# Feed-forward of a two-layer block: the first input block as seven products of halves, tile 0's products of two blocks ahead, weight sums two blocks ahead

## The chip, the cores and the metric

One core of a Trainium2 chip (trn2) runs the whole program in one launch. The metric is device time in microseconds; what is compared is the median of several runs. A profile records one execution and shows its span, from the first instruction to the last.

## The reference, cut to what matters

Two blocks follow each other. The first (attention, an mLSTM mixer and a layer of picked experts) is untouched here. The second has two layers, each with a mixer and this feed-forward, on 256 tokens with 1024 features in float32:

```python
def causal_dwconv(x, w): ...            # width 3, per column

def conv_glu_ffn(h, ffn_w_in, ffn_conv_w, ffn_conv_b, ffn_w_out):
    u = causal_dwconv(h @ ffn_w_in, ffn_conv_w) + ffn_conv_b
    gate, up = jnp.split(u, 2, axis=-1)         # 2816 columns each
    return (jax.nn.gelu(gate, approximate=True) * up) @ ffn_w_out

x = x + rms_norm(mix, norm_post_mix[l])
h = rms_norm(x, norm_pre_ffn[l])
f = conv_glu_ffn(h, ...)
x = x + rms_norm(f, norm_post_ffn[l])
```

## The kernel before

The tokens lie in two tiles of 128. `HN2` holds the normed rows; TensorE transposes them (`transposed`, eight matmuls a tile), ScalarE copies the result to `XTP`, [128, 8, 256], four of the eight k-tiles at a time (`turned`, one copy per half). The input matrix is worked through in 11 blocks (`FBLK`) of 256 gate and 256 up columns, 2 MB each, which SyncE loads into four ring slots.

Blocks 1 to 10 are computed after Winograd's form of Strassen's scheme: the tokens are halved into tile 0 and tile 1, the k-tiles into 0 to 3 and 4 to 7, the columns into gate and up, and seven products of halves take the place of eight. A product (`products`) is eight matmuls of 128x128 with four accumulations each. VectorE makes what goes in and comes out: `token_sums` the four sums of token halves once a layer (`ASUM`); `weight_sums(b)` the sums t1, t2, t4 in `TB` and one in place in the ring (four passes over 128x1024); `column_sums(b)` seven additions over 128x256 that turn the products in PSUM into the block's columns `CB`. ScalarE copies the products that are used more than once from PSUM (`CP1`, `CP5`). Block 0 alone is computed plainly: 64 matmuls, tile 0 first, then tile 1, read straight from PSUM.

Then, per block: ScalarE applies the first tap and the bias (`YG`), VectorE the two other taps (`convolved`, twice), ScalarE the gelu, VectorE the gated product (`gated_products`). The output matrix follows on TensorE with a scheme of the same kind (`plain_products`, `added_up`).

Each engine runs its own list in order, and counting semaphores join them. TensorE writes to four PSUM banks in turn (`bank_d`): before the k-th bank is written, k - 4 reads must have been counted in `d_free`, which VectorE or ScalarE raises when it has read a bank. A block uses four banks: products 1 and 2 (need only the block's own weights and tile 0), then 5 and 3, then 6 and 7, then 4. `d_full` counts the finished banks.

VectorE's order in a layer: norm of the mixer's output for tile 0 (`post_norm(0)`, `pre_norm(0)`), the same for tile 1, `token_sums`, `weight_sums(1)`; then for b from 0 to 9: `column_sums(b)` and `weight_sums(b + 1)` unless b is 0, `convolved(b, 0)`, `convolved(b, 1)`, `gated_products(b)`. After the norm of tile 0's rows it waits in `post_norm(1)` for ScalarE's sums of squares.

The lines by which the rows are followed: L859 transposes, L1768 ScalarE's copies of transposed tiles, L1279 block 0's matmuls, L908 `products`, L1313 output products; on VectorE L2363 the start of `post_norm`, L2357 the normed rows, L2580 to L2585 `token_sums`, L2893 to L2898 `weight_sums`, L2869 to L2881 `column_sums`, L2935 `convolved`, L2949 `gated_products`. L895, L896 are TensorE's, L1809 ScalarE's in the expert stage of the first block.

Of the kernel before, what the change touches and what calls it, by code (L numbers as in the profile page):

```python
# [22 lines left out]
ALU = mybir.AluOpType  # L23
# [3 lines left out]
P = 128  # L27
D = 1024
KT = D // P
SEQ, CTX = 256, 256  # L30
# [93 lines left out]
def program(nc, a, out):  # L124
    with ExitStack() as ctx:
# [169 lines left out]
        TB = [v(at_, 3, 4, 2 * P) for at_ in (BASE + 2048, C0 + 8192)]  # L295
        ASUM = [v(BASE + 5120, 4, P), v(BASE + 5632, 4, P), v(2048, 4, P, of=XT), v(2560, 4, P, of=XT)]
# [19 lines left out]

        def fast_block(L, b):
            return (FBLK - 1) * L + b - 1
# [118 lines left out]
        def _(pe):  # L437
# [461 lines left out]
            for L in range(DEPTH):  # L899
# [365 lines left out]
                m["ffn"], m["fast"] = [], {}  # L1265
                at["ffn_w"].append(c["w"])

                for b in range(FBLK):
                    w = weights(512)
                    if b == 0:  # L1270
                        o2 = [bank_d(), bank_d()]
                        for i in range(2):
                            if i == 1:
                                transposed(m, 1, 4 * L + 4)
                            pe.wait_ge(a_free, m["turned"])
                            for g in range(2):
                                for wh in range(2):
                                    for k in range(KT):
                                        ins = mm(o2[g][:, wh * SEQ + i * P:wh * SEQ + (i + 1) * P], w[:, k, wh * 256 + g * P:wh * 256 + (g + 1) * P],  # L1279
                                                 XTP[:, k, i * P:(i + 1) * P], start=k == 0, stop=k == KT - 1)  # L1280
                                if i == 1:
                                    ins.then_inc(d_full, 1)
                        m["ffn"] += [c["d"] - 1, c["d"]]
                        pe.wait_ge(a_free, c["a"])
                        m["acc"] = c["a"]
                        acc = [PS[:, 4 + (c["a"] + n) % 4, :] for n in range(4)]
                    if b:
                        made = 4 * fast_block(L, b)
                        t1, t2, t4 = (TB[b % 2][:, n, :, :] for n in range(3))
                        o = bank_d()  # L1290
                        products(o, 0, 0, 0, w, XTP[:, 0:4, 0:P])
                        products(o, 1, 4, 0, w, XTP[:, 4:8, 0:P]).then_inc(d_full, 1)
                        m["fast"][b] = c["d"]
                        o = bank_d()
                        pe.wait_ge(sem("a_sums"), L + 1)
# [3 lines left out]
                        o = bank_d()  # L1299
                        pe.wait_ge(sem("w_sums"), made + 3)  # L1300
                        products(o, 0, 0, 0, t2, ASUM[1])
                        products(o, 1, 0, 256, w, ASUM[2]).then_inc(d_full, 1)
                        o = bank_d()
                        pe.wait_ge(sem("w_sums"), made + 4)
                        products(o, 0, 0, 0, t4, XTP[:, 4:8, P:2 * P]).then_inc(d_full, 1)
                    was_read("d")
# [243 lines left out]
        def _(act):  # L1550
# [259 lines left out]
            for L in range(DEPTH):  # L1810
# [179 lines left out]
                x_squares(1, 4 * L + 6)  # L1990
                turned(1)

                for b in range(FBLK):
                    if b:
                        first = m["fast"][b]
                        act.wait_ge(d_full, first)
                        act.copy(CP1, PS[:, (first - 1) % 4, 0:2 * P].rearrange("p (g t) -> p g t", g=2)).then_inc(sem("fast_copy"), 1)
                        act.wait_ge(d_full, first + 1)
                        act.copy(CP5, PS[:, first % 4, 2 * P:4 * P].rearrange("p (g t) -> p g t", g=2)).then_inc(sem("fast_copy"), 1)
                        act.wait_ge(sem("fast_sums"), fast_block(L, b) + 1)  # L2000
                    for g in range(2):
                        n = 2 * b + g
                        N = 2 * FBLK * L + n
                        if b == 0:
                            act.wait_ge(d_full, m["ffn"][n])
                        if N >= 4:
                            act.wait_ge(sem("gu_ready"), N - 3)
                        for wh in range(2):
                            f = wh * DFF // P + n
                            src = CB[:, g, wh, :] if b else PS[:, (m["ffn"][n] - 1) % 4, wh * SEQ:(wh + 1) * SEQ]  # L2010
# [33 lines left out]
        def _(dve):  # L2044
# [510 lines left out]
            for L in range(DEPTH):  # L2555
# [19 lines left out]
                def token_sums(sums, turned, done):  # L2575
# [4 lines left out]
                    tt(s1, a21, a22, ALU.add)  # L2580
# [274 lines left out]
                post_norm(0, mixed_tile0)  # L2855
                pre_norm(0, 2 * L + 2)
                post_norm(1, mixed_tile1)
                pre_norm(1, 2 * L + 2)

                token_sums(ASUM, m["turned"], sem("a_sums"))  # L2860

                def column_sums(b):

                    copied = 2 * fast_block(L, b)
                    part = "p (g t) -> p g t"
                    o = full()
                    dve.wait_ge(sem("fast_copy"), copied + 1)
                    dve.drain()
                    tt(CB[:, :, 0, 0:P], o[:, 2 * P:4 * P].rearrange(part, g=2), CP1, ALU.add).then_inc(d_free, 1)  # L2869
                    o = full()  # L2870
                    dve.wait_ge(sem("fast_copy"), copied + 2)
                    tt(CP35, o[:, 0:2 * P].rearrange(part, g=2), CP5, ALU.add).then_inc(d_free, 1)
                    o = full()
                    tt(CU2, o[:, 0:2 * P].rearrange(part, g=2), CP1, ALU.add)
                    dve.drain()
                    tt(CU3, o[:, 2 * P:4 * P].rearrange(part, g=2), CU2, ALU.add).then_inc(d_free, 1)
                    tt(CB[:, :, 1, 0:P], CU2, CP35, ALU.add)
                    dve.drain()
                    tt(CB[:, :, 1, P:SEQ], CU3, CP5, ALU.add)
                    o = full()  # L2880
                    tt(CB[:, :, 0, P:SEQ], CU3, o[:, 0:2 * P].rearrange(part, g=2), ALU.subtract).then_inc(d_free, 1)  # L2881
                    dve.drain().then_inc(sem("fast_sums"), 1)  # L2882

                def weight_sums(b):
# [3 lines left out]
                    t1, t2, t4 = (TB[b % 2][:, j, :, :] for j in range(3))  # L2888
# [9 lines left out]
                    tt(t4, t2, b21, ALU.subtract).then_inc(sem("w_sums"), 1)  # L2898

# [25 lines left out]
                def convolved(b, g):  # L2925

                    n = 2 * b + g
                    o = full() if b == 0 else None
                    dve.wait_ge(sem("ffn_tap"), 2 * FBLK * L + n + 1)
                    for s in range(1, 3):  # L2930
                        for wh in range(2):
                            f = wh * DFF // P + n
                            y = YG[:, n % 4, wh, s:SEQ]
                            x = CB[:, g, wh, 0:SEQ - s] if b else o[:, wh * SEQ:(wh + 1) * SEQ - s]
# [3 lines left out]
                    if b == 0:  # L2938
                        ins.then_inc(d_free, 1)
                        dve.drain().then_inc(sem("ffn_conv"), 1)  # L2940
                    else:
                        ins.then_inc(sem("ffn_conv"), 1)
# [9 lines left out]
                for b in range(FBLK - 1):  # L2952
                    if b:
                        column_sums(b)
                        weight_sums(b + 1)
# [86 lines left out]
```

## Time and profile before

| | |
|---|---|
| runs | 1764.49, 1765.11, 1768.34 us; median 1765.11 |
| span of the profiled execution | 1697.5 us |
| TensorE (PE) busy | 1465.2 us, 86% |
| VectorE (DVE) busy | 1274.4 us, 75% |
| ScalarE (ACT) busy | 554.8 us, 33% |
| GpSimd (POOL) busy | 604.5 us, 36% |
| granted TensorE clock, mean | 0.943 |

The profiled execution's own time outside the span is not recorded; the median of the runs stands 67.6 us above its span. The two layers' feed-forward parts lie at 1092 to 1298 us and at 1480 to 1686 us of the span. The busy shares are averages over stages with different limits; the feed-forward part is read by itself below.

### The profile page before, as it was taken

Reading aid. Unit: us, or ns where it says so; the run is one execution under the profiler, and the core shown is the slowest. Engines: PE = TensorE matmul, PEld = TensorE weight load, DVE = VectorE, ACT = ScalarE, POOL = GpSimd, SP = SyncE. Lnnn points to the kernel's source line nnn. Section 1 sums busy time; section 2 is a strip of 40 time slices with the busy share of each in tenths; the row PEclk is TensorE's granted clock in tenths of the full one; section 3 lists DMA queues with packets and bytes.
Section 4 is the critical chain, followed back from the end, with each engine's and each line's share of the span. In section 5 each row is a group of like instructions: output and inputs, shape, how many; then the busy total and the mean of one; then the engine's idle time right before and its main releaser. Section 6 shows DMA issues by size and latency. Waiting matters only on the chain.

```text
span 1697.5 us, 22640 instructions
## 1 busy us (share of the span) xinstructions
PE 1465.2 (86%) x7548; PEld 942.4 (56%) x7548; DVE 1274.4 (75%) x2708; ACT 554.8 (33%) x1549; POOL 604.5 (36%) x611
## 2 busy tenths in 40 slices
PE   7998999896969577646648999999999999999997
PEld 2645574343435122212213797699944797699953
DVE  1687777777777777778877687489986688479985
ACT  2234334443434243323322264222201254322210
POOL 0004036777777777777774002100011002100010
PEclk9999999998989799868768999999999999999999
DMA  9885059999999999999999541275553432085141
GB/s 365 304 289 219 24 218 405 409 409 409 409 403 407 409 403 409 390 398 405 398 405 384 193 147 51 77 259 174 175 181 105 149 116 85 28 296 161 51 156 67
DMA packets 170745, 438.77 MB, mean 258 GB/s; under 512 B 12531, under 2 KB 59027, under 8 KB 170500
## 3 DMA queue, kind: packets, MB, share of 16 engines
q0 software_dynamic: 81824, 299.86, 45.1%
q1 hardware_dynamic: 88806, 137.46, 23.3%
q8 instruction: 61, 1.00, 0.2%
q14 instruction: 54, 0.44, 0.1%
HBM read 436.23 MB, written 1.05 MB: 258 GB/s over the span
## 4 chain that ended last, share of the span: by engine, by line
PE 58%; DMA 12%; POOL 10%; DVE 9%; issue 6%; ACT 2%; DVEq 2%; SPq 1%; ACTq 0%; POOLq 0%
PE psum L908 19%; DMA arena<-in_expert_u,indices 11%; PE psum L1313 7%; POOL arena L1497 5%; POOL arena L1490 4%; PE psum L895 3%; PE psum L914 3%; PE psum L896 3%; PE psum L939 2%; DVE arena L2532 2%; PE psum L701 2%; PE psum L1279 2%; PE psum L584 2%; PE psum L1243 2%; PE psum L681 1%
## 5 line engine op out<-in xcount | busy, mean ns | idle before, releaser
L2532 DVE CUSTOM_DVE_ANT_0 arena<-arena,psum 128x1024 f32<-128x1024 f32 x256 | 312.6, 1221 | 142.5 <-DMA arena<-in_expert_u,indices 121.9
L895 PE MATMUL psum<-arena 128*128 128x512 f32 x380 | 237.9, 712 | 184.7 <-ACT arena L1809 182.9
L1490 POOL DMA_INDIRECT arena<-in_expert_u,indices x256 | 259.6, 1014 | 93.4 <-issue 66.3
L1497 POOL DMA_INDIRECT arena<-in_expert_v,indices x255 | 246.9, 968 | 82.6 <-issue 68.6
L895 PEld LDWEIGHTS psum<-arena 128*128 128x128 f32 x380 | 68.0, 213 | 310.0 <-ACT arena L1809 289.0
L896 PE MATMUL psum<-arena 128*128 128x512 f32 x380 | 221.4, 668 | 0.0
L1432 POOL TENSOR_TENSOR small<-small 128x1 f32<-128x1 f32 (+5 forms) x30 | 32.1, 1070 | 485.4 <-DVE small L2738 191.8
L908 PE MATMUL psum<-activations_T,weight_ring 128*128 128x128 f32 x1664 | 194.5, 275 | 0.0
L908 PEld LDWEIGHTS psum<-activations_T,weight_ring 128*128 128x128 f32 x1664 | 190.3, 192 | 1.0 <-issue 0.8
L1797 ACT ACTIVATE activations_T<-activations_T 128x1 f32<-128x1 f32 x256 | 51.9, 203 | 392.9 <-DVE activations_T L2532 392.7
L896 PEld LDWEIGHTS psum<-arena 128*128 128x128 f32 x380 | 82.0, 216 | 109.7 <-issue 109.7
L1536 POOL DMA_DIRECT2D weight_ring<-in_ffn_w_out x8 | 5.6, 703 | 286.6 <-PE psum L908 265.4
L1313 PE MATMUL psum<-arena 128*128 128x512 f32 x232 | 102.5, 592 | 0.0
L908 PE MATMUL psum<-arena 128*128 128x128 f32 x832 | 98.3, 275 | 0.0
L908 PEld LDWEIGHTS psum<-arena 128*128 128x128 f32 x832 | 95.6, 192 | 0.1
L2394 DVE SCALAR_TENSOR_TENSOR arena<-arena,activations_T 128x1024 f32<-128x1024 f32 x63 | 81.0, 1286 | 5.8
L1809 ACT ACTIVATE arena<-arena,activations_T 128x128 f32<-128x128 f32 x191 | 76.7, 401 | 17.1 <-PE psum L896 4.2
L1801 ACT ACTIVATE activations_T<-activations_T,arena 128x1 f32<-128x1 f32 x256 | 75.5, 295 | 17.9 <-issue 0.4
L1313 PEld LDWEIGHTS psum<-arena 128*128 128x128 f32 x232 | 44.0, 190 | 54.5 <-issue 54.5
L2935 DVE SCALAR_TENSOR_TENSOR arena<-arena,small 128x255 f32<-128x255 f32 (+1 forms) x160 | 68.5, 480 | 3.0
L2015 ACT ACTIVATE arena<-arena 128x256 f32<-128x256 f32 x44 | 18.3, 417 | 141.0 <-DVE arena L2935 138.3
L2011 ACT ACTIVATE arena<-arena,small 128x256 f32<-128x256 f32 x80 | 41.5, 590 | 69.0 <-DVEq L2882 69.0
(499 smaller groups left out, 2478.3 us busy)
## 6 DMA issues: line engine op xcount, KB each, us to landing
weight_ring<-in_ffn_w_in SPq DMA_DIRECT2D x44, 1024.0 KB, 7.7
weight_ring<-in_w_in SPq DMA_DIRECT2D x14, 2048.0 KB, 9.2
weight_ring<-in_w_ada SPq DMA_DIRECT2D x8, 2048.0 KB, 11.2
arena<-in_ffn_w_out POOLq DMA_DIRECT2D x14, 1024.0 KB, 7.0
weight_ring<-in_w_out SPq DMA_DIRECT2D x6, 2048.0 KB, 8.5
weight_ring<-in_w_ada SPq DMA_DIRECT2D x16, 512.0 KB, 9.9
weight_ring<-in_w_pq SPq DMA_DIRECT2D x4, 2048.0 KB, 12.8
weight_ring<-in_ffn_w_out POOLq DMA_DIRECT2D x8, 1024.0 KB, 5.3
```

The source lines that it names most:

```text
L895: mm(o0, DIAG[:, j % ND, :], v_row(n)[:, 0:512], start=m == 0, stop=last)
L896: mm(o1, DIAG[:, j % ND, :], v_row(n)[:, 512:1024], start=m == 0, stop=last).then_inc(sem("v_used"), 1)
L908: ins = mm(bank[:, e], tiles[:, k0 + k, f0 + g * P:f0 + (g + 1) * P], moving[:, k, :], start=k == 0, stop=k == 3)
L1313: return mm(bank, rows, columns, start=b == 0, stop=b == FBLK - 1)
L1490: nc.gpsimd.indirect_dma_start(u_row(g), None, a["expert_u"], bass.IndirectOffsetOnAxis(ap=where, axis=0)).then_inc(sem(f"u_row{g % NU}"), 16)
L1497: nc.gpsimd.indirect_dma_start(v_row(g), None, a["expert_v"], bass.IndirectOffsetOnAxis(ap=where, axis=0)).then_inc(sem(f"v_row{g % NV}"), 16)
L1797: af(GELU[:, i, m:m + 1], DOT[:, i, m:m + 1], ACT.Gelu)
L1801: ins = act.mul(PICKW[:, i, m:m + 1], GELU[:, i, m:m + 1], GW[:, i, m:m + 1])
L1809: act.mul(DIAG[:, j % ND, :], ident, PICKW[:, i, m:m + 1]).then_inc(sem("diag"), 1)
L2394: stt(ACC, row, w, ACC, ALU.mult, ALU.add).then_inc(sem("v_added"), 1)
L2532: ttr(out=u_row(n), in0=u_row(n), in1=h2, scale=1.0, scalar=0.0, op0=ALU.mult, op1=ALU.add, accum_out=DOT[:, i, m:m + 1]).then_inc(sem("u_ ...
L2935: ins = stt(y, x, FW2[:, L, f, 2 - s:3 - s], y, ALU.mult, ALU.add)
```

## The change

1. Block 0 is computed as seven products too. Its weight sums get tiles of their own (`TB0`) and are made by VectorE between the norms of tile 0 and tile 1. Its column sums are made as for the other blocks; products 1, 2 and 4 are first copied whole from PSUM by ScalarE (`COPY0`, `COPY4`).
2. TensorE begins with products 1 and 2 of block 0 and of block 1 (32 matmuls, which need tile 0 only). The transposes of tile 1 stand in them, four matmuls ahead of the end. Block 1's products are copied from PSUM by ScalarE (`COPY1`). Then comes block 0's product 4, ahead of its others.
3. `token_sums` reports its first sum by itself.
4. In VectorE's loop `column_sums(0)` is new, and `weight_sums(b + 2)` takes the place of `weight_sums(b + 1)` (block 1's are still made ahead of the loop, in the round of block 9 none).

```diff
+        def weight_sums_of(b):
+            return TB0 if b == 0 else [TB[b % 2][:, n, :, :] for n in range(3)]
 # TensorE
+                def first_products(o, w, split=None):
+                    products(o, 0, 0, 0, w, XTP[:, 0:4, 0:P])
+                    for g in range(2):
+                        if g and split:
+                            split()
+                        for k in range(4):
+                            ins = mm(o[:, (2 + g) * P:(3 + g) * P], w[:, 4 + k, g * P:(g + 1) * P], XTP[:, 4 + k, 0:P], start=k == 0, stop=k == 3)
+                    ins.then_inc(d_full, 1)
+                def fourth_product(b):
+                    o = bank_d()
+                    pe.wait_ge(sem("w_sums"), 4 * fast_block(L, b) + 4)
+                    products(o, 0, 0, 0, weight_sums_of(b)[2], XTP[:, 4:8, P:2 * P]).then_inc(d_full, 1)
+                early = [weights(512), weights(512)]
+                pe.wait_ge(a_free, m["turned"])
+                first_products(bank_d(), early[0])
+                first_products(bank_d(), early[1], lambda: transposed(m, 1, 4 * L + 4))
+                pe.wait_ge(a_free, c["a"])
...
+                fourth_product(0)
                 for b in range(FBLK):
-                    w = weights(512)
-                    if b == 0:
-                        (64 matmuls, tile 0, transposed(m, 1, ...), tile 1)
+                    w = early[b] if b < 2 else weights(512)
+                    if b >= 2:
+                        first_products(bank_d(), w)
+                        m["fast"][b] = c["d"]
+                    o = bank_d()
+                    if b == 0:
+                        pe.wait_ge(sem("a_sums"), 2 * L + 1)
+                        products(o, 1, 0, 0, t1, ASUM[0])
+                        pe.wait_ge(sem("a_sums"), 2 * L + 2)
+                        products(o, 0, 4, 256, w, ASUM[3]).then_inc(d_full, 1)
...
+                    if b:
+                        fourth_product(b)
 # ScalarE, behind the squares of tile 1
+                act.wait_ge(d_full, n)
+                act.copy(COPY0, PS[:, (n - 1) % 4, :]).then_inc(d_free, 1)
                 turned(1)
+                act.wait_ge(d_full, n + 1)
+                act.copy(COPY1, PS[:, n % 4, :]).then_inc(d_free, 1)
+                act.wait_ge(d_full, n + 2)
+                act.copy(COPY4, PS[:, (n + 1) % 4, 0:2 * P].rearrange(part, g=2)).then_inc(d_free, 1)
 # VectorE
                 post_norm(0, mixed_tile0)
                 pre_norm(0, 2 * L + 2)
+                weight_sums(0)
                 post_norm(1, mixed_tile1)
                 pre_norm(1, 2 * L + 2)
...
                 weight_sums(1)
                 for b in range(FBLK - 1):
-                    if b:
-                        column_sums(b)
-                        weight_sums(b + 1)
+                    column_sums(b)
+                    if b + 2 < FBLK:
+                        weight_sums(b + 2)
                     for g in range(2):
                         convolved(b, g)
                     gated_products(b)
```

## Rows read from the trace of the kernel before

**Rows 1.** The page's first line.

```profile
span 1697.5 us, 22640 instructions
```

**Rows 2.** Chain of waits, 1060 to 1300 us: start us, us, what.

```profile
1108.90 125.07 PE psum L908 x1120
1233.96 55.81 PE psum L1313 x130
```

**Rows 3.** Busy us by stretch (blocks 5-9): length, PE, PEld, DVE, ACT, POOL; PEclk, DMA.

```profile
1158.70:1221.30 62.60, 62.60 (x564) 62.60 (x563) 57.98 (x106) 17.22 (x40) 0.00 (x0) 1.00 0.51 169
```

**Rows 4.** TensorE's timeline from 1092: start, us, line, operation, count [idle before <-releaser].

```profile
1092.58 7.31 PE L1279 MATMUL psum<-activations_T,weight_ring 128*128 128x128 f32 x64
1099.72 1.04 PE L859 MATMUL psum<-arena 128*128 128x128 f32 x8
1101.49 7.41 PE L1279 MATMUL psum<-activations_T,weight_ring 128*128 128x128 f32 x64 [0.73 <-ACT activations_T L1768]
1108.74 5.52 PE L908 MATMUL psum<-activations_T,weight_ring 128*128 128x128 f32 x48
```

**Rows 5.** Timeline of VectorE, 1086 to 1114 us.

```profile
1093.50 0.15 DVE L2363 TENSOR_SCALAR small<-small 128x1 f32<-128x1 f32 x1 [5.93 <-ACT arena L1969]
...
1098.58 0.75 DVE L2357 TENSOR_SCALAR arena<-arena,small 128x1024 f32<-128x1024 f32 x1 [0.72 <-POOL small L1432]
...
1104.21 1.22 DVE L2893 TENSOR_TENSOR arena<-weight_ring 128x1024 f32<-128x1024 f32 x1
```

**Rows 6.** Timeline of VectorE, 1113 to 1136 us.

```profile
1114.00 0.42 DVE L2869 TENSOR_TENSOR arena<-psum,arena 128x256 f32<-128x256 f32 x1
1116.56 0.42 DVE L2872 TENSOR_TENSOR arena<-psum,arena 128x256 f32<-128x256 f32 x1 [2.13 <-ACT arena L1999]
1119.66 0.42 DVE L2874 TENSOR_TENSOR arena<-psum,arena 128x256 f32<-128x256 f32 x1 [2.67 <-PE psum L908]
...
1122.00 1.23 DVE L2893 TENSOR_TENSOR arena<-weight_ring 128x1024 f32<-128x1024 f32 x1
...
1126.92 3.56 DVE L2935 SCALAR_TENSOR_TENSOR arena<-arena,small 128x255 f32<-128x255 f32 x8
...
1131.48 0.42 DVE L2869 TENSOR_TENSOR arena<-psum,arena 128x256 f32<-128x256 f32 x1
```

**Rows 7.** Timeline of ScalarE, 1090 to 1114 us.

```profile
1100.36 1.07 ACT L1768 COPY activations_T<-psum 128x512 f32<-128x512 f32 x2 [2.71 <-PE psum L859]
```

**Rows 8.** VectorE's waits, 1092 to 1640: total us, times, longest.

```profile
DVE arena L2874 <- PE psum L908: 5.3, 2, 2.7
...
DVE arena L2872 <- ACT arena L1999: 4.3, 2, 2.1
```

**Rows 9.** Timeline of VectorE, column sums of block 4, and of block 10 last.

```profile
1156.56 0.42 DVE L2869 TENSOR_TENSOR arena<-psum,arena 128x256 f32<-128x256 f32 x1
...
1158.55 0.43 DVE L2879 TENSOR_TENSOR arena<-arena 128x256 f32<-128x256 f32 x1
1158.96 0.42 DVE L2881 TENSOR_TENSOR arena<-arena,psum 128x256 f32<-128x256 f32 x1
...
1169.07 0.42 DVE L2869 TENSOR_TENSOR arena<-psum,arena 128x256 f32<-128x256 f32 x1
...
1236.33 0.43 DVE L2879 TENSOR_TENSOR arena<-arena 128x256 f32<-128x256 f32 x1
1236.67 0.41 DVE L2881 TENSOR_TENSOR arena<-arena,psum 128x256 f32<-128x256 f32 x1
```

**Rows 10.** Timeline of TensorE in the expert stage, 645 to 692 us.

```profile
651.36 1.12 PE L895 MATMUL psum<-arena 128*128 128x512 f32 x2 [2.40 <-ACT arena L1809]
...
663.25 1.93 PE L895 MATMUL psum<-arena 128*128 128x512 f32 x2 [3.14 <-ACT arena L1809]
...
676.42 1.45 PE L895 MATMUL psum<-arena 128*128 128x512 f32 x2 [2.67 <-ACT arena L1809]
```

**Rows 11.** Busy time by stretch in the expert stage; columns as in rows 3.

```profile
663.50:666.80 3.30, 3.30 (x5) 1.24 (x5) 2.75 (x7) 0.90 (x3) 2.39 (x4) 0.50 1.02 408
```

More of the change, by code:

```diff
@@ L295, in program @@
         TB = [v(at_, 3, 4, 2 * P) for at_ in (BASE + 2048, C0 + 8192)]
+        TB0 = [v(at_, 4, 2 * P) for at_ in (C0 + 4096, C0 + 5120, C0 + 2048)]
+        COPY0, COPY1, COPY4 = v(C0 + 1536, 512), v(C0 + 1024, 512), v(3072, 2, P, of=XT)
         ASUM = [v(BASE + 5120, 4, P), v(BASE + 5632, 4, P), v(2048, 4, P, of=XT), v(2560, 4, P, of=XT)]
@@ L315, in wo2 @@
             return RING[:, (FBLK + L) % WSLOTS, (n - 3) * 2 * D:(n - 2) * 2 * D].rearrange("p (g n) -> p g n", g=2)
+        def weight_sums_of(b):
+            return TB0 if b == 0 else [TB[b % 2][:, n, :, :] for n in range(3)]
         def fast_block(L, b):
-            return (FBLK - 1) * L + b - 1
+            return FBLK * L + b
         SS, MS, RS, HALF, MX, SM, RC, MN = (small(32) for _ in range(8))
@@ L1263, in _ @@
                 was_read("d")
-                m["ffn"], m["fast"] = [], {}
+                m["fast"] = {}
                 at["ffn_w"].append(c["w"])
-                for b in range(FBLK):
-                    w = weights(512)
-                    if b == 0:
[L1271 to L1286, printed above, removed]
-                    if b:
[L1288 to L1295, printed above, removed]
@@ new lines, in _ @@
+                early = [weights(512), weights(512)]
[3 more added lines that the diff above has]
+                pe.wait_ge(a_free, c["a"])
+                m["acc"] = c["a"]
+                acc = [PS[:, 4 + (c["a"] + n) % 4, :] for n in range(4)]
+                fourth_product(0)
+                for b in range(FBLK):
+                    w = early[b] if b < 2 else weights(512)
+                    made = 4 * fast_block(L, b)
+                    t1, t2, t4 = weight_sums_of(b)
+                    m["fast"][b] = c["d"]
+                    if b >= 2:
+                        first_products(bank_d(), w)
+                        m["fast"][b] = c["d"]
+                    o = bank_d()
+                    if b == 0:
+                        pe.wait_ge(sem("a_sums"), 2 * L + 1)
+                        products(o, 1, 0, 0, t1, ASUM[0])
+                        pe.wait_ge(sem("a_sums"), 2 * L + 2)
+                        products(o, 0, 4, 256, w, ASUM[3]).then_inc(d_full, 1)
+                    else:
@@ L1298, in _ @@
                         products(o, 1, 0, 0, t1, ASUM[0]).then_inc(d_full, 1)
[L1299 to L1306, printed above, removed]
+                    o = bank_d()
+                    pe.wait_ge(sem("w_sums"), made + 3)
+                    products(o, 0, 0, 0, t2, ASUM[1])
+                    products(o, 1, 0, 256, w, ASUM[2]).then_inc(d_full, 1)
+                    if b:
+                        fourth_product(b)
+                    was_read("d", 1 if b == 0 else 0)
                 q1, q2, q6, q5 = acc
@@ L1990, in _ @@
                 x_squares(1, 4 * L + 6)
+                n = m["fast"][0] - 2
+                part = "p (g t) -> p g t"
+                act.wait_ge(d_full, n)
+                act.copy(COPY0, PS[:, (n - 1) % 4, :]).then_inc(d_free, 1)
                 turned(1)
+                act.wait_ge(d_full, n + 1)
+                act.copy(COPY1, PS[:, n % 4, :]).then_inc(d_free, 1)
+                act.wait_ge(d_full, n + 2)
+                act.copy(COPY4, PS[:, (n + 1) % 4, 0:2 * P].rearrange(part, g=2)).then_inc(d_free, 1)
+                act.drain().then_inc(sem("fast_copy"), 1)
                 for b in range(FBLK):
-                    if b:
-                        first = m["fast"][b]
+                    first = m["fast"][b]
+                    if b >= 2:
                         act.wait_ge(d_full, first)
[L1997 to L2000, printed above, removed]
+                        act.copy(CP1, PS[:, (first - 1) % 4, 0:2 * P].rearrange(part, g=2)).then_inc(sem("fast_copy"), 1)
+                    act.wait_ge(d_full, first + 1)
+                    act.copy(CP5, PS[:, first % 4, 2 * P:4 * P].rearrange(part, g=2)).then_inc(sem("fast_copy"), 2 if b == 1 else 1)
+                    act.wait_ge(sem("fast_sums"), fast_block(L, b) + 1)
                     for g in range(2):
@@ L2003, in _ @@
                         N = 2 * FBLK * L + n
-                        if b == 0:
-                            act.wait_ge(d_full, m["ffn"][n])
                         if N >= 4:
@@ L2009, in _ @@
                             f = wh * DFF // P + n
-                            src = CB[:, g, wh, :] if b else PS[:, (m["ffn"][n] - 1) % 4, wh * SEQ:(wh + 1) * SEQ]
+                            src = CB[:, g, wh, :]
                             ins = af(YG[:, n % 4, wh, :], src, ACT.Identity, scale=FW2[:, L, f, 2:3], bias=FB2[:, L, f:f + 1])
@@ L2573, in quarter_sums, with token_sums @@
                     tt(t4, t2, b21, ALU.subtract).then_inc(done, 1)
-                def token_sums(sums, turned, done):
+                def token_sums(sums, turned, done, first=None):
                     dve.wait_ge(a_free, turned)
@@ L2579, in token_sums @@
                     a11, a12, a21, a22 = (XTP[:, k:k + 4, t:t + P] for t in (0, P) for k in (0, 4))
-                    tt(s1, a21, a22, ALU.add)
+                    ins = tt(s1, a21, a22, ALU.add)
+                    if first:
+                        ins.then_inc(first, 1)
                     tt(s3, a11, a21, ALU.subtract)
@@ L2853, in mixed_tile1 @@
                         tt(MON[:, 1, e], full(), NW[:, 1, e], ALU.mult).then_inc(d_free, 1)
[L2855 to L2882, printed above, removed]
                 def weight_sums(b):
@@ L2887, in weight_sums @@
                     w = slot8(SLOTS[n], 512)
-                    t1, t2, t4 = (TB[b % 2][:, j, :, :] for j in range(3))
+                    t1, t2, t4 = weight_sums_of(b)
                     b11, b12, b21, b22 = (w[:, k:k + 4, f:f + 256] for k in (0, 4) for f in (0, 256))
@@ L2898, in weight_sums, with column_sums @@
                     tt(t4, t2, b21, ALU.subtract).then_inc(sem("w_sums"), 1)
+                post_norm(0, mixed_tile0)
+                pre_norm(0, 2 * L + 2)
+                weight_sums(0)
+                post_norm(1, mixed_tile1)
+                pre_norm(1, 2 * L + 2)
+                token_sums(ASUM, m["turned"], sem("a_sums"), sem("a_sums"))
+                def column_sums(b):
+                    copied = 2 * fast_block(L, b)
+                    part = "p (g t) -> p g t"
+                    if b >= 2:
+                        o, p1 = full(), CP1
+                        dve.wait_ge(sem("fast_copy"), copied + 1)
+                        dve.drain()
+                        tt(CB[:, :, 0, 0:P], o[:, 2 * P:4 * P].rearrange(part, g=2), p1, ALU.add).then_inc(d_free, 1)
+                    else:
+                        both = (COPY1 if b else COPY0).rearrange("p (n g t) -> p n g t", n=2, g=2)
+                        p1 = both[:, 0, :, :]
+                        c["d"] += 0 if b else 3
+                        dve.wait_ge(sem("fast_copy"), copied + 1)
+                        dve.drain()
+                        tt(CB[:, :, 0, 0:P], both[:, 1, :, :], p1, ALU.add)
+                    o = full()
+                    dve.wait_ge(sem("fast_copy"), copied + 2)
+                    tt(CP35, o[:, 0:2 * P].rearrange(part, g=2), CP5, ALU.add).then_inc(d_free, 1)
+                    o = full()
+                    tt(CU2, o[:, 0:2 * P].rearrange(part, g=2), p1, ALU.add)
+                    dve.drain()
+                    tt(CU3, o[:, 2 * P:4 * P].rearrange(part, g=2), CU2, ALU.add).then_inc(d_free, 1)
+                    tt(CB[:, :, 1, 0:P], CU2, CP35, ALU.add)
+                    dve.drain()
+                    tt(CB[:, :, 1, P:SEQ], CU3, CP5, ALU.add)
+                    if b:
+                        o = full()
+                        tt(CB[:, :, 0, P:SEQ], CU3, o[:, 0:2 * P].rearrange(part, g=2), ALU.subtract).then_inc(d_free, 1)
+                    else:
+                        tt(CB[:, :, 0, P:SEQ], CU3, COPY4, ALU.subtract)
+                    dve.drain().then_inc(sem("fast_sums"), 1)
                 def out_weight_sums(b):
@@ L2927, in convolved @@
                     n = 2 * b + g
-                    o = full() if b == 0 else None
                     dve.wait_ge(sem("ffn_tap"), 2 * FBLK * L + n + 1)
@@ L2933, in convolved @@
                             y = YG[:, n % 4, wh, s:SEQ]
-                            x = CB[:, g, wh, 0:SEQ - s] if b else o[:, wh * SEQ:(wh + 1) * SEQ - s]
+                            x = CB[:, g, wh, 0:SEQ - s]
                             ins = stt(y, x, FW2[:, L, f, 2 - s:3 - s], y, ALU.mult, ALU.add)
@@ L2937, in convolved @@
                             dve.drain()
[L2938 to L2942, printed above, removed]
+                    ins.then_inc(sem("ffn_conv"), 1)
                 def gated_products(b):
```

1 line of the change is left out of this document (removed).

## The prediction

> **What bounds the kernel now.** I read the views from the end backwards. The span is 1697.5 us [rows 1]; the median of the three runs shown is 1765.1 us, so some 67.6 us lie around the span, and no edit touches them. I make the sum in the span and carry the difference to the median. Then the chain of waits through the feed-forward part of layer 0 [rows 2]: 1120 instructions of the helper `products` in one unbroken piece of 125.07 us, and behind them the output products. TensorE ends everything last here. Then busy time by stretch [rows 3]: in 62.60 us of input blocks TensorE is busy for all 62.60 us at clock 1.00, and VectorE for 57.98. So TensorE binds, but VectorE is nearly full in the same loop, and a reader should stop there: work taken from TensorE returns only while VectorE keeps up. What couples them are the four PSUM banks of `bank_d`: bank k may be written when the bank four before it has been read.
>
> **What TensorE saves.** One matmul of 128x128 is two instructions; 64 of them run from 1092.58 to 1099.72, 0.1116 us each [rows 4]. A product of halves is 16 instructions, 1.785 us. Block 0 was 128 instructions (14.28 us) and becomes seven products, 112 (12.50 us). That is 1.79 us a layer, 3.57 in all, if nothing else changes.
>
> **The start, step by step (layer 0).** Tile 0's share is 64 instructions in both kernels: before all of block 0's, now 32 of block 0 and 32 of block 1. The new order puts 56 of them ahead of the wait for tile 1's normed rows and eight behind the transposes. TensorE comes to that wait at 1092.58 + 56 x 0.1116 = 1098.83; VectorE's normed rows are done at 1098.58 + 0.75 = 1099.33 [rows 5]. So it idles about 0.6 us there, but the eight instructions behind the transposes cover ScalarE's two copies, for which it idled 0.73 us before [rows 4]. It goes on at about 1101.4 instead of 1101.49: 0.1 us won.
>
> Block 0's own weight sums are new on VectorE: four passes, which took from 1122.00 to 1126.92 for another block, 4.92 us [rows 6]. They stand between the two tiles' norms, where VectorE idles 5.93 us until 1093.50 for ScalarE's squares [rows 5]: 1087.57 + 4.92 = 1092.5, 1.0 us to spare. I cost them at nothing; without that cover, tile 1's norm and all behind it would move by what sticks out. ScalarE's first full-bank copy falls into its 2.71 us of idle time before the transposed tile; two such copies took 1.07 us [rows 7]. The other two wait for products that end at about 1101.4 and 1103.2, and VectorE is at weight sums until 1109. Both cost nothing. Blocks 2 and 3 are loaded as before; their sums move earlier, yet no sooner than 1112, and before, block 2's sums at 1122 waited for no load. The matmuls of block 0 now wait for weight and token sums; block 0's are ready at 1092.5, and the first token sum (0.69 us from about 1101.4) is ready before the product with it starts at 1103.2.
>
> **VectorE's queue, where the time goes.** Before: weight sums of block 1 from 1104.21 [rows 5], block 0's convolution, then at 1114.00 block 1's column sums, in which VectorE idles 2.13 us for ScalarE and 2.67 us for TensorE [rows 6]; both layers do it, 4.3 and 5.3 us in two times each [rows 8]. Then block 2's weight sums (4.92), convolution and gating (1126.92 to 1131.48, 4.56), and at 1131.48 the first addition of block 2's column sums, which frees the bank that block 3's first products write. TensorE wanted it at 1108.74 + 2 x 12.50 = 1133.74: 1.8 us of slack.
>
> Now two things come ahead of that addition: block 0's column sums, and block 3's weight sums (made two blocks ahead). What goes is the idle time. A column sum without waits: one turn of the loop is 12.51 us (1156.56 to 1169.07) less 4.92 and 4.56, 3.03, of which 0.07 is a wait, as its last step takes 0.41 in the loop and 0.34 with nothing to wait for [rows 9]: 2.96. In order: block 1's weight sums end at 1109.0; column sums of block 0 do two additions and wait for TensorE, whose block 0 ends at 1101.4 + 80 x 0.1116 = 1110.3; the rest as at 1119.66 to 1122.00 (2.34, of which 0.1 was a wait), so 1112.75; block 2's weight sums to 1117.65; convolution and gating of block 0 to 1122.2; column sums of block 1 to 1125.2; block 3's weight sums to 1130.1; convolution and gating of block 1 to 1134.65; then the addition, done at 1135.1.
>
> TensorE meanwhile: block 1 ends at 1110.3 + 8.93 = 1119.2, block 2's first products at 1122.8, where the second bank waits for an addition done at 1123.0 (0.25 us lost); block 2 ends at 1132.0. It then stands still until 1135.1 plus some 0.1 for the signal: **a stall of about 3.1 us (2.7 to 3.5)**. Block 3 starts at 1135.2 instead of 1133.74: 1.45 us later, although 1.79 us of matmuls are gone. From there VectorE turns in 12.44 (12.51 less the 0.07) and TensorE in 12.50, so no further stall, and nothing is given back: the output products follow without a gap in both [rows 2]. The last round saves VectorE its weight sums (4.92), too late for TensorE. The stall's cost is 1.45 us a layer, 2.9 in all.
>
> **The clock.** The feed-forward part has run at granted clock 1.00 [rows 3], with no idle time above 0.73 us [rows 4]. So its own rows don't show what a gap of 3 us does. The nearest are in the expert stage [rows 10]: after 2.40 us idle the pair of matmuls took 1.12 us; after 3.14 us 1.93, with a granted clock of 0.50 (1.2 of 2.4 GHz) in that stretch [rows 11]; after 2.67 us 1.45, the fall coming within the pair. The stretch from 663.50 to 666.80 ran at that clock throughout: half of its 3.3 us was lost, about 1.7. So the price of the gap lies between 0 and 1.7 us a layer. I take 1.7, since 3.1 is nearer to 3.14 than to 2.40. It isn't covered: TensorE is the later engine after it, and VectorE pins itself to it again.
>
> The Trainium skill, "TensorE: Matmul & The Clock Gate", section "What's actually happening", calls the slow stretch run-variable: the chip's monitor runs free of the kernel's start. By that the same gap could lower the clock in one run or layer and not in another, and the sum would lie between the two cases below; the trace bears it out near the edge, as one gap of 2.40 us left the clock alone and one of 2.67 did not [rows 10].
>
> Sum a layer: 1.45 + 1.7 = 3.15, in two layers 6.3: span 1703.8, time **1771.4**, own range 1769.5 to 1773.5.
>
> **The rivals.** (a) The stall alone, the clock stays: 1765.1 + 2.9 = 1768.0. For it: dense work before the gap; against: the row at 3.14 us. One layer of two gives 1769.7. (b) The other side: TensorE's saving returns whole, 2 x (1.79 + 0.1) = 3.8 us: 1761.3. The mechanism would be that VectorE reaches block 2's first addition by 1131.9, so that block 3's bank is free when TensorE comes; from there on the loop is TensorE's. For it: VectorE's 4.8 us of idle time in block 1 are more than the 3.0 us of added column sums. Against: block 3's weight sums (4.92) now stand ahead of that addition too, and the idle time left in the new order is the 1 us at block 0's end. It decides in 3.2 us. (c) Block 0's weight sums outgrow their gap: from 1.0 us over on, each microsecond delays tile 1 in both layers; at twice the time, 3.9 x 2 more than forecast, 1779. Nothing in the rows speaks for it. (d) The matmuls don't get fewer: excluded by the diff.
>
> **How the numbers follow.** Stall with clock fall 0.50, stall alone 0.20, saving returned 0.17, sums outgrowing the gap 0.05, something unseen 0.08. A measurement of this kernel tells about 0.2% (3.5 us) from no change: below 1761.6 is faster, above 1768.6 slower. Faster: over half of (b) and a little unseen, 0.12. Same: two thirds of (a), the rest of (b), half of the unseen, 0.25. Slower: 0.63. To hold 8 in 10 the range must take in (a) and (b): 1761.0 to 1773.5.
>
> **What would show it.** In the changed kernel's timeline of TensorE: an idle time of about 3 us ahead of block 3's first products in each layer, released by the first addition of the column sums, and matmuls at half clock behind it; about 0.6 us at tile 1's transposes; none at the copies. VectorE's idle time in block 1's column sums gone, and its queue unbroken from block 0's end to block 3. Wrong would be: TensorE without a gap at block 3 (then (b)), a gap with PEclk 1.00 (then (a)), or VectorE's norm of tile 1 later than 1098.6 (then (c)).

## The result, and the profile after

| | before | after |
|---|---|---|
| median of 9 runs each | 1763.1 us | 1768.2 us |
| ratio | | 1.0029, 95% interval 1.0018 to 1.0039 |
| profiled execution: its span | 1697.5 | 1762.1 |
| input blocks of layer 0 (first product to first output product) | 141.22 | 144.15 |
| the same, layer 1 | 141.22 | 142.92 |
| TensorE's longest gap in them | 0.73 | 2.99 |

The change makes the kernel 5.1 us slower (3.2 to 6.9); the forecast was 6.3. The time came out at 1768.2 us, for 1771.4 forecast; 2.0 us of that difference are the median of before, which was 1765.1 in the first three runs and is 1763.1 in nine. In the profiled execution the input blocks of the two layers are 2.93 + 1.70 = 4.63 us longer than before; as a whole (1764.0 us) it was the fastest of the nine, so its stages are compared and not its time.

In the new kernel's rows, L864 is the transposes, L913 `products`, L1280 the second of a block's first two products (block 1's has the transposes in it), L2379 the normed rows, L2385 the start of `post_norm`, L2888 to L2893 `weight_sums`, L2911 the first addition of the column sums for blocks from 2 on, L2918 that for blocks 0 and 1, L2970 the convolution. First TensorE's timeline (start us, us, engine, line, operation, count, idle time before), which answers to [rows 4]:

```profile
1152.96 1.95 PE L913 MATMUL psum<-activations_T,weight_ring 128*128 128x128 f32 x16
...
1159.77 1.09 PE L864 MATMUL psum<-arena 128*128 128x128 f32 x8 [0.39 <-DVE arena L2379]
...
1161.59 2.05 PE L913 MATMUL psum<-activations_T,arena 128*128 128x128 f32 x16
...
1195.51 3.50 PE L913 MATMUL psum<-activations_T,weight_ring 128*128 128x128 f32 x16 [2.99 <-DVE arena L2911]
...
1550.16 1.09 PE L864 MATMUL psum<-arena 128*128 128x128 f32 x8 [0.39 <-DVE arena L2379]
...
1585.91 2.02 PE L913 MATMUL psum<-activations_T,weight_ring 128*128 128x128 f32 x16 [2.99 <-DVE arena L2911]
```

The reader is to see two things: a gap of 2.99 us at the same place in both layers, released by the addition L2911, and that the 16 instructions behind it took 3.50 us in layer 0 and 2.02 in layer 1. The busy time by stretch (columns as in [rows 3]) says why:

```profile
1195.30:1198.50 3.20, 2.99 (x14) 3.02 (x15) 2.85 (x8) 0.73 (x2) 0.00 (x0) 0.50 1.09 363
1198.70:1290.00 91.30, 91.30 (x820) 91.30 (x820) 83.67 (x156) 25.68 (x60) 0.00 (x0) 1.00 0.49 159
1586.00:1686.00 100.00, 100.00 (x894) 99.87 (x895) 90.85 (x172) 27.57 (x64) 0.00 (x0) 1.00 0.31 101
```

Granted clock 0.50 (1.2 of 2.4 GHz) behind the gap of layer 0 and 1.00 behind that of layer 1; after that no gap of more than 0.2 us in either. VectorE's timeline answers to [rows 5, 6]:

```profile
1153.88 0.15 DVE L2385 TENSOR_SCALAR small<-small 128x1 f32<-128x1 f32 x1 [1.03 <-ACT arena L1983]
...
1158.95 0.75 DVE L2379 TENSOR_SCALAR arena<-arena,small 128x1024 f32<-128x1024 f32 x1 [0.72 <-POOL small L1446]
...
1170.82 0.42 DVE L2923 TENSOR_TENSOR arena<-psum,arena 128x256 f32<-128x256 f32 x1 [0.67 <-PE psum L913]
...
1173.03 1.23 DVE L2888 TENSOR_TENSOR arena<-weight_ring 128x1024 f32<-128x1024 f32 x1
...
1182.51 0.42 DVE L2918 TENSOR_TENSOR arena<-arena 128x256 f32<-128x256 f32 x1
...
1185.46 1.23 DVE L2888 TENSOR_TENSOR arena<-weight_ring 128x1024 f32<-128x1024 f32 x1 [0.20 <-issue]
...
1194.94 0.42 DVE L2911 TENSOR_TENSOR arena<-psum,arena 128x256 f32<-128x256 f32 x1
```

From the first product (1152.96) the addition begins 41.98 us on; the forecast had it begin at 1134.65 from 1092.58, 42.07. The idle time of 5.93 us before the norm of tile 1 [rows 5] is 1.03 us, the weight sums of block 0 having filled it, and in the column sums 0.67 us of waiting is left of the 4.8.

One number ahead of the prediction is put right here: the 67.6 us between the first trace's span and the median of the runs do not lie around the span. After's profiled execution took 1764.0 us with a span of 1762.1, so some 2 us lie around a span. The first trace starts the feed-forward part at 1092.6 us; other traces have it at 1151 to 1163. It holds the same 22640 instructions as the second trace of before (e0 below), and the 60.6 us between the two arise in the stages from about 217 to 931 us of its span, where the expert stage lies: from 400 to 650 us its DMA moved 406 GB/s, the second trace's 362. So that execution went through the stages ahead faster; why stays open. The forecast was made of differences inside the part, and the part takes the same time in both traces.

### The profile page after: what moved, and what is told of

Its sections match the earlier page's. It is cut to its first block, busy times and chain, and to the rows that moved or that the text cites. A ratio compares the mean times of both kernels' runs of the same rounds, so it can differ in the third digit from the quotient of the medians.

```text
span 1762.1 us, 22595 instructions
## 1 busy us (share of the span) xinstructions
PE 1470.9 (83%) x7516; PEld 947.2 (54%) x7516; DVE 1285.7 (73%) x2730; ACT 553.1 (31%) x1555; POOL 609.6 (35%) x611
## 4 chain that ended last, share of the span: by engine, by line
PE 55%; DVE 13%; POOL 10%; issue 10%; DMA 4%; DVEq 3%; ACT 2%; another core or an unknown queue 2%; SPq 0%; ACTq 0%; POOLq 0%
PE psum L913 15%; PE psum L1327 6%; POOL arena L1511 5%; PE psum L900 5%; POOL arena L1504 5%; PE psum L901 4%; DVE arena L2554 3%; DMA arena<-in_expert_u,indices 3%; PE psum L919 3%; PE psum L944 2%; PE psum L1280 2%; PE psum L706 2%; PE psum L589 2%; PE psum L1248 1%
## 5 line engine op out<-in xcount | busy, mean ns | idle before, releaser
L900 PE MATMUL psum<-arena 128*128 128x512 f32 x380 | 241.7, 722 | 223.0 <-ACT arena L1823 110.1
L1511 POOL DMA_INDIRECT arena<-in_expert_v,indices x255 | 251.4, 986 | 130.4 <-issue 66.2
L900 PEld LDWEIGHTS psum<-arena 128*128 128x128 f32 x380 | 71.1, 216 | 342.7 <-issue 202.3
L901 PE MATMUL psum<-arena 128*128 128x512 f32 x380 | 225.9, 680 | 1.1 <-issue 1.1
L913 PE MATMUL psum<-activations_T,weight_ring 128*128 128x128 f32 x1440 | 175.3, 277 | 6.0 <-DVE arena L2911 6.0
L913 PEld LDWEIGHTS psum<-activations_T,weight_ring 128*128 128x128 f32 x1440 | 168.8, 193 | 8.9 <-issue 8.1
L901 PEld LDWEIGHTS psum<-arena 128*128 128x128 f32 x380 | 83.9, 221 | 115.0 <-issue 115.0
L913 PE MATMUL psum<-arena 128*128 128x128 f32 x896 | 106.1, 275 | 0.0
L913 PEld LDWEIGHTS psum<-arena 128*128 128x128 f32 x896 | 103.1, 192 | 0.1
L1327 PE MATMUL psum<-arena 128*128 128x512 f32 x232 | 102.5, 592 | 0.0
L2970 DVE SCALAR_TENSOR_TENSOR arena<-arena,small 128x254 f32<-128x254 f32 (+1 forms) x176 | 75.3, 479 | 5.7 <-ACT arena L2033 2.4
L1327 PEld LDWEIGHTS psum<-arena 128*128 128x128 f32 x232 | 43.9, 190 | 54.5 <-issue 54.3
L2033 ACT ACTIVATE arena<-arena,small 128x256 f32<-128x256 f32 x88 | 45.7, 590 | 74.8 <-DVEq L2934 74.8
```

The lines of the kernel that those rows point to most:

```text
L900: mm(o0, DIAG[:, j % ND, :], v_row(n)[:, 0:512], start=m == 0, stop=last)
L901: mm(o1, DIAG[:, j % ND, :], v_row(n)[:, 512:1024], start=m == 0, stop=last).then_inc(sem("v_used"), 1)
L913: ins = mm(bank[:, e], tiles[:, k0 + k, f0 + g * P:f0 + (g + 1) * P], moving[:, k, :], start=k == 0, stop=k == 3)
L1327: return mm(bank, rows, columns, start=b == 0, stop=b == FBLK - 1)
L1511: nc.gpsimd.indirect_dma_start(v_row(g), None, a["expert_v"], bass.IndirectOffsetOnAxis(ap=where, axis=0)).then_inc(sem(f"v_row{g % NV}"), 16)
```

## The experiments

**The kernel before, once more (e0_before).** No edit.

> The kernel before, profiled once more on the chip of the experiments, for its rows beside theirs. Expected by both theories: feed-forward part of a layer from the first product of block 0 to the first output product 141.2 us on TensorE, no idle time above 0.8 us in it, granted clock 1.00 throughout.

Span 1758.0 for 1760.05 us. TensorE's timeline at the first layer:

```profile
1153.16 7.31 PE L1279 MATMUL psum<-activations_T,weight_ring 128*128 128x128 f32 x64
1160.31 1.04 PE L859 MATMUL psum<-arena 128*128 128x128 f32 x8
1162.07 7.41 PE L1279 MATMUL psum<-activations_T,weight_ring 128*128 128x128 f32 x64 [0.73 <-ACT activations_T L1768]
```

It is [rows 4] shifted by 60.58 us, and the input blocks take 141.22 us in both layers again. The stage can be compared to 0.1 us between traces, while whole runs differ by several us, mostly from the stages ahead: e3's trace below has a span 5.5 us longer, and 5.2 of them lie ahead of its first product.

**Weight sums one block ahead again (e1_one_ahead).** All else of the change stays.

```diff
                     column_sums(b)
-                    if b + 2 < FBLK:
-                        weight_sums(b + 2)
+                    if b:
+                        weight_sums(b + 1)
```

> The changed kernel with one line of VectorE's loop undone: weight sums made one block ahead again (block 0's seven products stay). Theory S (block 3's weight sums, queued ahead of the addition that frees block 3's bank, are the stall): VectorE reaches block 2's first addition about 4.9 us earlier, TensorE has no gap above 0.5 us at block 3, clock 1.00, feed-forward part 139.3 us a layer, and the time is 3.8 us below the kernel before (1759.3 for 1763.1). Rival R (block 0's added column sums and VectorE's load in itself are the stall): a gap of 2 us or more stays and the time is that of the kernel before or above. Rival W (the weight sums one block ahead come too late for TensorE): the gap moves into block 2, released by a pass of the weight sums.

VectorE's timeline up to the addition, and TensorE's waits in layer 0's input blocks (who waited for whom, total us, times, longest):

```profile
1184.36 3.57 DVE L2970 SCALAR_TENSOR_TENSOR arena<-arena,small 128x255 f32<-128x255 f32 x8 [1.19 <-ACT arena L2033]
...
1188.93 0.43 DVE L2918 TENSOR_TENSOR arena<-arena 128x256 f32<-128x256 f32 x1
...
1191.81 1.23 DVE L2888 TENSOR_TENSOR arena<-weight_ring 128x1024 f32<-128x1024 f32 x1
...
1201.29 0.42 DVE L2911 TENSOR_TENSOR arena<-psum,arena 128x256 f32<-128x256 f32 x1
```

```profile
PE psum L864 <- DVE arena L2379: 0.4, 1, 0.4
```

From the first product at 1163.22 the addition comes after 38.07 us instead of 41.98: 3.9 us earlier and not the whole 4.9 of the weight sums, as VectorE now waits 1.19 us for ScalarE's first tap of block 0 (L2033), but enough. Nothing but the 0.39 us at the transposes is left, and the input blocks take 139.15 us in both layers, 2.07 less than before. Theory S holds, R and W fall. The ratio of the runs was 0.9949 (0.9935 to 0.9964), more than the two layers explain, so it was run again.

**The same kernel again (e7_one_ahead_again).**

> The one-block-ahead version once more, beside the changed kernel on one chip. Its feed-forward parts took 139.15 us a layer against 141.22 before, with output products 0.25 longer, so by the stages it should be 3.6 us (0.2%) below the kernel before. Theory S alone: ratio to before 0.998, interval down to 0.9965 at most. If the ratio of 0.995 of its first runs returns, something outside the feed-forward's input blocks gained as well.

Ratio 0.9980 (0.9968 to 0.9991), 1759.1 for 1763.3 us; input blocks 139.16 us twice. The output products took 0.31 us longer in each layer (68.79 and 66.57 from first to last, for 68.48 and 66.26 in the second trace of before), so the stages give -2 x 2.06 + 0.6 = -3.5 us, which is the 0.2% measured. Most of the 0.31 is lost at one place: the 13th instruction of the output products, which waits for VectorE's row sums, starts 5.41 us behind the first, for 5.15 in the second trace of before. The larger gain of the first runs did not return, and I don't count it. This version, the change without its last part, is faster than both kernels.

**The gap filled with work (e2_filled_gap).**

```diff
+                    if b == 3:
+                        products(acc[0], 0, 0, 0, w, XTP[:, 0:4, 0:P])
+                        for k in range(4):
+                            mm(acc[0][:, 0:P], w[:, k, 0:P], XTP[:, k, 0:P], start=k == 0, stop=k == 3)
                     if b >= 2:
                         first_products(bank_d(), w)
```

> The changed kernel with 12 more matmuls of 128x128 (24 instructions, 2.7 us) ahead of the wait for block 3's bank; they write a bank that the output products clear later, so nothing is computed with them. The order and the stall's end stay as they are; only the idle time is filled. Theory K (the idle time lowers the clock, which costs 1.2 to 1.7 us where it happens): granted clock 1.00 in both layers, gap below 0.5 us, time 1.4 to 3.4 us below the changed kernel, 2.9 to 3.4 above the kernel before. Rival: the clock is not what is lost, time equal to the changed kernel's (5 above before).

The gap (L1304 is the added matmuls, L2915 the addition that was L2911), and the clock in both layers:

```profile
1199.31 1.06 PE L1304 MATMUL psum<-activations_T,weight_ring 128*128 128x128 f32 x8
1200.58 2.05 PE L913 MATMUL psum<-activations_T,weight_ring 128*128 128x128 f32 x16 [0.22 <-DVE arena L2915]
```

```profile
1196.00:1204.00 8.00, 7.78 (x70) 7.59 (x69) 7.26 (x18) 2.44 (x7) 0.00 (x0) 1.00 0.65 214
1585.00:1593.00 8.00, 7.78 (x70) 7.59 (x69) 7.26 (x17) 2.59 (x7) 0.00 (x0) 1.00 0.71 218
```

Input blocks 142.60 and 142.92 us: the stall alone, 1.38 and 1.70 above before, with 24 useless instructions in it and no fall of the clock. Between this layer 0 and that of the change (144.15) lie 1.55 us; the change itself without a fall of the clock has 142.69 there (e8 below), so 1.46 of them are the clock's. The ratio to before, 1.0012 (0.9998 to 1.0026) or 2.1 us, fits the 2.9 to 3.4 expected, but its interval takes in no change and overlaps the change's own, so it is the stages that show this and not the run times.

**The bank freed by ScalarE (e5_bank_freed_by_act).** VectorE's order stays as changed.

```diff
-                    if b >= 2:
-                        act.wait_ge(d_full, first)
-                        act.copy(CP1, PS[:, (first - 1) % 4, 0:2 * P].rearrange(part, g=2)).then_inc(sem("fast_copy"), 1)
...
                     act.wait_ge(sem("fast_sums"), fast_block(L, b) + 1)
+                    if 1 <= b < FBLK - 1:
+                        coming_up = m["fast"][b + 1]
+                        act.wait_ge(d_full, coming_up)
+                        act.copy(CP1, PS[:, (coming_up - 1) % 4, 0:2 * P].rearrange(part, g=2))
+                        act.copy(CPB, PS[:, (coming_up - 1) % 4, 2 * P:4 * P].rearrange(part, g=2)).then_inc(d_free, 1)
+                        act.drain()
...
 # VectorE, column_sums, b >= 2
-                        tt(CB[:, :, 0, 0:P], o[:, 2 * P:4 * P].rearrange(part, g=2), p1, ALU.add).then_inc(d_free, 1)
+                        tt(CB[:, :, 0, 0:P], CPB, p1, ALU.add)
```

> The changed kernel, weight sums two blocks ahead as they are, but the bank of a block's first products is copied whole from PSUM by ScalarE before the taps of the block before (two copies of 0.35 us), so that ScalarE frees it and not VectorE's first addition. VectorE's order and load stay. Theory S (what TensorE waits for is the bank): no gap above 0.5 us at block 3, clock 1.00, feed-forward part 139.3 to 139.6 us, time 3.3 to 3.8 below the kernel before. Rival T (VectorE's throughput binds, and the bank is only where it shows): the gap moves to another bank in block 3 or 4 and the time stays at or above the kernel before.

TensorE's waits from the first product to the next layer's transposes, layer 0 (L865 transposes, L2383 normed rows, L1328 output products):

```profile
PE psum L865 <- DVE arena L2383: 1.5, 2, 1.1
PE psum L1328 <- DVE arena L2964: 0.5, 1, 0.5
```

No gap is left at any input block: 139.45 and 139.63 us. VectorE is as late as in the change (its first addition of block 2 comes 41.98 us behind the first product in both), and TensorE does not wait for it, so the bank is the link and not VectorE's throughput. Part of the debt shows later: the output products wait 0.5 us in layer 0 and 1.0 in layer 1 for VectorE's row sums (L2964) and take 69.21 and 67.52 us, 0.7 and 1.3 more. The stages sum to -1.8 - 1.6 + 2.0 = -1.4 us; the runs gave 0.9983 (0.9969 to 0.9998), 0.4 to 5.5 below before. The expected -3.3 to -3.8 left those output products out.

**Two blocks ahead, alone (e3_before_two_ahead).** The kernel before with

```diff
                     if b:
                         column_sums(b)
-                        weight_sums(b + 1)
+                    if b + 2 < FBLK:
+                        weight_sums(b + 2)
```

> The kernel before with the second part of the change alone: weight sums two blocks ahead, block 0 still plain. Theory S: VectorE has 4.8 us of idle time in block 1's column sums and one pass of weight sums fills it, so block 2's first addition comes no later, TensorE has no gap, feed-forward part 141.2 us, time that of the kernel before within 0.2%. Rival: two blocks ahead is harmful by itself; then a gap at block 3 and 1.5 us or more a layer.

The addition that frees block 3's bank:

```profile
1197.41 0.42 DVE L2869 TENSOR_TENSOR arena<-psum,arena 128x256 f32<-128x256 f32 x1
```

It comes 39.07 us behind the first product (1158.34), for 38.90 in before. Input blocks 141.33 and 141.34 us, 0.1 more than before, ratio 0.9995 (0.9978 to 1.0011): no difference. VectorE's 4.8 us of idle time in block 1's column sums [rows 6] pay for one block's weight sums; they don't pay for that and for block 0's column sums.

**Block 0's weight sums without their cover (e6_sums_uncovered).** The changed kernel with one line moved:

```diff
                 pre_norm(0, 2 * L + 2)
-                weight_sums(0)
                 post_norm(1, mixed_tile1)
                 pre_norm(1, 2 * L + 2)
+                weight_sums(0)
```

> The changed kernel with block 0's weight sums moved from VectorE's idle time ahead of tile 1's norm to behind it. If the cover in the prediction was real: TensorE waits some 3.1 us more for block 0's product 4 in each layer, VectorE's queue is later by 3.1 us, the gap at block 3 stays at 3.0, feed-forward part 3.1 us longer than the changed kernel's (145.7 to 147.3), and another 1.5 where the second gap lowers the clock: 6 to 9 us above the changed kernel. If the passes cost something in their old place too, the difference is smaller than 3 us a layer.

TensorE's two gaps of layer 0, then of layer 1, and the clock behind each:

```profile
1170.19 3.04 PE L913 MATMUL psum<-activations_T,arena 128*128 128x128 f32 x16 [3.00 <-DVE arena L2893]
1205.72 3.35 PE L913 MATMUL psum<-activations_T,weight_ring 128*128 128x128 f32 x16 [3.00 <-DVE arena L2911]
...
1565.25 2.02 PE L913 MATMUL psum<-activations_T,arena 128*128 128x128 f32 x16 [3.01 <-DVE arena L2893]
1599.15 2.02 PE L913 MATMUL psum<-activations_T,weight_ring 128*128 128x128 f32 x16 [2.99 <-DVE arena L2911]
```

```profile
1171.10:1174.30 3.20, 3.20 (x16) 3.20 (x16) 2.96 (x5) 0.37 (x1) 0.00 (x0) 0.50 1.03 393
1205.80:1208.40 2.60, 2.60 (x12) 2.60 (x13) 2.25 (x7) 0.41 (x1) 0.00 (x0) 0.50 1.08 361
1566.00:1569.00 3.00, 3.00 (x29) 3.00 (x28) 2.83 (x4) 0.37 (x1) 0.00 (x0) 1.00 1.03 392
1599.20:1602.00 2.80, 2.80 (x25) 2.80 (x26) 2.45 (x7) 0.59 (x2) 0.00 (x0) 1.00 1.10 365
```

Layer 1 takes 146.09 us, 3.17 more than the change's 142.92: the price of the passes without cover, as worked out. Layer 0 takes 148.79. Two falls of the clock cost it 1.63 and 1.33 us: behind the first gap 64 instructions take 8.85 us from start to start, for 7.22 in layer 1, behind the second 16 take 3.19 for 1.86. Only 2.70 us lie between the layers, as layer 1 has 0.26 us of its own (e8: 142.95 for 142.69). Ratio to before 1.0078 (1.0053 to 1.0102), four runs; the median is 10.0 us above that of the changed kernel beside it (e8), where 6 to 9 was expected and the stages give 6.1 + 3.1 = 9.2.

**The changed kernel again (e8_change_again).**

> The changed kernel once more. Feed-forward parts 142.6 to 142.9 us without a fall of the clock and 144.2 with one, gaps of 3.0 us at block 3 in both layers; time 2.8 to 6 us above the kernel before, by how many of the two gaps lower the clock. A clock that stays at 1.00 in both layers in one profile would show that the gap alone does not decide it.

The gaps of both layers, and the clock behind each:

```profile
1199.16 2.02 PE L913 MATMUL psum<-activations_T,weight_ring 128*128 128x128 f32 x16 [3.00 <-DVE arena L2911]
...
1588.11 2.02 PE L913 MATMUL psum<-activations_T,weight_ring 128*128 128x128 f32 x16 [3.00 <-DVE arena L2911]
```

```profile
1199.20:1202.60 3.40, 3.40 (x31) 3.40 (x32) 3.05 (x7) 1.18 (x3) 0.00 (x0) 1.00 1.08 357
1588.20:1591.60 3.40, 3.40 (x31) 3.40 (x32) 3.05 (x7) 1.23 (x3) 0.00 (x0) 1.00 1.09 360
```

Ratio 1.0025 (1.0012 to 1.0039). Gaps of 3.00 us in both layers, granted clock 1.00 behind both; input blocks 142.69 and 142.95 us. The same gap in the same place of the same kernel lowered the clock in one execution (after, layer 0) and not in another. Layer 0 is the cleanest price of that fall: 144.15 - 142.69 = 1.46 us.

## Why the prediction was right, step by step

- **TensorE binds, VectorE nearly.** Right: e1 frees TensorE from VectorE and the 2.07 us come back in each layer (1.79 of fewer matmuls and 0.1 won at the start were forecast). The start gives more than was said: TensorE goes on behind the transposed tile 8.63 us after its first product (1161.59), for 8.91 before [rows 4]. That is 0.28 won, and 1.79 + 0.28 is the 2.07.
- **The start.** Right: 0.39 us idle at the transposes (about 0.6 was said), none at the copies, weight sums inside the idle time with 1.03 us to spare (1.0 was said). That the cover was real was shown by e6: 3.17 us a layer without it.
- **The stall at block 3.** Right in place, releaser and size: 2.99 us (3.1). Its cause is shown from two sides: taking away what stands ahead of the addition (e1) or taking the bank away from VectorE (e5) removes it; two blocks ahead by itself does nothing (e3). Its cost was 1.47 us in layer 0 (e8) and 1.70 to 1.73 in layer 1, for 1.45. The excess of layer 1 goes with VectorE's turns: in the trace of after L2911 follows itself in 12.43 us there, but twice in 12.79, and TensorE waits 0.13 us again at one block; in both of these turns VectorE stands still for 0.42 us ahead of L2928, an addition behind a drain, and the profile shows nothing that it waited for; why stays open.
- **The clock: the term that was mis-sized.** I put 1.7 us into both layers. Where the clock fell it cost 1.47 us (after) and 1.63 and 1.33 (e6), and it fell behind 3 of the 8 gaps of 2.99 to 3.01 us in three profiled executions (after, e6, e8): three of the four in layer 0, none of the four in layer 1, too few to say what decides it. So the mean is 4.43 / 8 = 0.55 us a gap, and the stalls' 1.47 + 1.72 and 2 x 0.55 make 4.3 us, inside 3.2 to 6.9. That the forecast of 6.3 lies inside as well is in part luck: by the same rows no fall makes 3.2 us, one 4.7 and two 6.1, and the measured interval holds all three. The step that failed was to choose between the ends by the nearest row: [rows 10] has a fall at 2.67 us, and I took the price to be certain at 3.1. The Trainium skill's "TensorE: Matmul & The Clock Gate", section "What's actually happening", calls the slow stretch at a kernel's start run-variable. The traces agree for a gap: granted clock 0.50 behind layer 0's in after, 1.00 behind the same one in e8. The sum had given that no weight. The two rows that the prediction named as bearing it out don't show it, as their gaps differ in length (2.40 and 2.67 us).
- **Nothing is given back.** Right: behind the gap TensorE runs without another of more than 0.2 us, and the output products take 68.47 us as before.
- **The rivals.** (a) occurred in e8, and its case of one layer of two, 4.6 us, is what the trace of after shows (4.63). That the measured 1768.2 stands beside its 1768.0 says nothing, as the median of before moved by 2.0 us in between. (b) did not occur; its condition (VectorE at the addition 3.2 us sooner) is what e1 made true, and its gain came: 4.1 us in the input blocks, for 3.8 forecast, of which 0.6 are lost again at the output products (e7). (c) did not occur by itself.

## What to carry to other kernels

When an engine that is second in line is 93% busy, count what a saving on the first engine adds to the second one's queue, and look for the one instruction in that queue that returns a buffer. Work made further ahead is not free in an in-order queue: what is queued ahead of that instruction delays it by all that the queue's idle time does not take up (3.9 us here, 0.2 in e3). A part of a change can be harmless alone and harmful together with another, so undo the parts one at a time.

## What the hardware showed that was not expected

A gap of 3.0 us on an otherwise dense TensorE may lower the clock or not: 0.50 behind three of eight, 1.00 behind five, and at one place of one kernel either, by the execution. In the expert stage of before, where TensorE has many gaps, 2.67 us had been enough [rows 10]. VectorE's loop, once it waits for nothing, turns in 12.43 us against TensorE's 12.50, as forecast, so that it never makes up a debt of 3 us within the ten blocks. In layer 1 two of its turns are 0.36 us longer, at the same two turns in after and e8.
